# DeltaNet preparation: the triangular inverse kept as compact 32x32 diagonal blocks, with the last level across halves

## The diff under test

The diagonal blocks of the inverse up to 32x32 are stored without the zeros beside them: the tile of the inverse, its transpose and the masked product have 192 columns in place of 384 (`SW` for `GW`). Levels 1 to 4 are products in four 32x32 tiles of the array, one for each quarter of the partitions (24 matmuls in place of 12, each with half the columns). Level 0 is formed by a new product with the unit matrix (`turn_first`), a mask on VectorE and one GpSimd operation, in the transposed layout; a VectorE transposition makes the other. Level 5 takes only the block between the two halves of a chunk: two products of twelve 32x32 matmuls, with ScalarE doing the copies between (`across_in`, `across_out`) and no mask, subtraction or transposition. ScalarE also spreads the diagonal blocks into a full tile `FT` (`diagonal`), which `solve` reads. The core of the diff:

```diff
-                X = sbuf(st, "Xl", [P, 4, GW])
-                DT = sbuf(st, "DT", [P, 3, 2, GW])
+                X = sbuf(st, "Xl", [P, 4, SW])
+                DT = sbuf(st, "DT", [P, 3, 2, SW])
+                FT = sbuf(st, "FT", [P, 2, 2, GW])
...
+                across = lambda r, d: (2 * r + d, 2 * r + 1 - d)
...
+                        def diagonal(G):
+                            for d in range(2):
...
+                                for k in range(4):
+                                    last = nc.scalar.copy(side(FT[part(k), G % 2, d], k % 2), v6(DT[part(k), G % 3, d]))
+                                last.then_inc(diag_done, 1)
+
+                        def across_in(G):
+                            for d in range(2):
+                                c = chain(G, d)
+                                act.wait_ge(x_prod[c], nth(G, LAST))
+                                nc.scalar.copy(X[:, c], psum[:, 4 + c, 0:SW]).then_inc(x5_done, 1)
+
+                        def across_out(G):
+                            for d in range(2):
+                                c = chain(G, d)
+                                act.wait_ge(dt_prod[c], nth(G, LAST))
+                                for r in range(2):
+                                    k, o = across(r, d)
+                                    last = nc.scalar.mul(side(FT[part(k), G % 2, d], 1 - d), v6(psum[part(k), 4 + c, 0:SW]), -1.0)
+                                last.then_inc(ft_done, 1)
...
+                            if a == 0 and G:
+                                diagonal(G - 1)
+                            if a == 1 and G:
+                                across_in(G - 1)
+                                across_out(G - 1)
...
+                        def turn_first(H):
+                            pe.wait_ge(it_done, 2 * H + 2)
+                            for d in range(2):
+                                for m, q in heads:
+                                    for k in range(4):
+                                        last = nc.tensor.matmul(psum[part(k), 2 + d, sub(q, m)], WT[part(k), H, d, piece(q, m, k % 2)],
+                                                                cst("unit")[part(k)], start=True, stop=True)
+                                last.then_inc(l0_prod, 1)
...
                         def lower(G, v):
...
+                                ways = [(k, k) for k in range(4)] if v < LAST else [across(r, d) for r in range(2)]
                                 for m, q in heads:
-                                    for r in range(2):
-                                        b = blk(q, m)
-                                        last = nc.tensor.matmul(psum[half(r), 4 + c, b], WT[half(r), G, d, b], U[half(r), G, d, b], start=True, stop=True)
+                                    for k, o in ways:
+                                        last = nc.tensor.matmul(psum[part(o), 4 + c, sub(q, m)], WT[part(k), G, d, piece(q, m, o % 2)],
+                                                                U[part(k), G, d, sub(q, m)], start=True, stop=True)
                                 last.then_inc(x_prod[c], 1)
...
                         def correct(G, v):
...
                                 for m, q in heads:
-                                    for r in range(2):
-                                        b = blk(q, m)
-                                        last = nc.tensor.matmul(psum[half(r), 4 + c, b], X[half(r), c, b], DT[half(r), G % 3, d, b], start=True, stop=True)
+                                    for k, o in ways:
+                                        last = nc.tensor.matmul(psum[part(k), 4 + c, sub(q, m)], X[part(o), c, sub(q, m)],
+                                                                DT[part(o), G % 3, d, sub(q, m)], start=True, stop=True)
                                 last.then_inc(dt_prod[c], 1)
...
                         for G, a, live in slots:
...
+                            if a == 1 and G + 1 < NT:
+                                turn_first(G + 1)
...
+                        def mask_first(H):
+                            for d in range(2):
+                                lo = d * LAST * SUB
+                                dve.wait_ge(l0_prod, 2 * H + d + 1)
+                                nc.vector.tensor_tensor(v6(U[:, H, d, 0:SW]), v6(psum[:, 2 + d, 0:SW]), b6(cst("level", lo, lo + SUB)), ALU.mult).then_inc(m0_done, 1)
...
                         def update(G, v):
                             for d in range(2):
                                 c = chain(G, d)
-                                dve.wait_ge(dt_prod[c], nth(G, v - 1) + 1)
-                                nc.vector.tensor_tensor(DT[:, G % 3, d], DT[:, G % 3, d], psum[:, 4 + c, 0:GW], ALU.subtract).then_inc(dt_done[c], 1)
-                                if v < LAST:
-                                    dve.wait_ge(dt_done[c], nth(G, v - 1) + 1)
-                                    turn_inverse(G, d)
+                                dve.wait_ge(dt_prod[c], nth(G, v))
+                                nc.vector.tensor_tensor(DT[:, G % 3, d], DT[:, G % 3, d], psum[:, 4 + c, 0:SW], ALU.subtract).then_inc(dt_done[c], 1)
+                                dve.wait_ge(dt_done[c], inner(G, v))
+                                nc.vector.transpose(U[:, G, d, 0:SW], DT[:, G % 3, d]).then_inc(d_done[c], 1)
```

More of the change, by code:

```diff
@@ L48 @@
 CHUNK = 64
+SUB = 32
 NLEV = 6
@@ L84, in shape_constants @@
     parts["half"] = np.concatenate([np.repeat((i[:, None] // CHUNK) == r, P, 1) for r in range(2)], 1)
-    j, n = i[:, None] % CHUNK, np.arange(CHUNK)[None, :]
+    j, n = i[:, None] % SUB, np.arange(SUB)[None, :]
     lev = []
     for d in range(2):
-        for v in range(NLEV):
+        for v in range(NLEV - 1):
             s = 1 << v
@@ L91, in shape_constants @@
     parts["level"] = np.concatenate(lev, 1)
+    parts["unit"] = j == n
+    j, n = i[:, None] % CHUNK, np.arange(CHUNK)[None, :]
     reach = np.concatenate([j <= n, j >= n], 1)
@@ L94, in shape_constants @@
     parts["beyond"] = np.where(reach, 0.0, -BIG)
-    parts["unit"] = j == n
     parts["before"] = i[:, None] < i[None, :]
@@ L1183, in phase_gdn_prepare @@
             GW = GH * CHUNK
+            SW = GH * SUB
             LAST = NLEV - 1
             with st:
-                X = sbuf(st, "Xl", [P, 4, GW])
-                DT = sbuf(st, "DT", [P, 3, 2, GW])
+                X = sbuf(st, "Xl", [P, 4, SW])
+                DT = sbuf(st, "DT", [P, 3, 2, SW])
+                FT = sbuf(st, "FT", [P, 2, 2, GW])
                 kg = sbuf(st, "kg", [P, 2, 2, GW])
@@ L1201, in phase_gdn_prepare @@
                     S("q_turned"), S("q_copied"), S("ko_done"), S("kg_done"))
-                masked, dt1_done, u_prod, wt_prod, u_copied, wt_copied = (
-                    S("masked"), S("dt1_done"), S("u_prod"), S("wt_prod"), S("u_copied"), S("wt_copied"))
+                l0_prod, m0_done, u0_done, dt0_done, u_prod, wt_prod, u_copied, wt_copied = (
+                    S("l0_prod"), S("m0_done"), S("u0_done"), S("dt0_done"), S("u_prod"), S("wt_prod"), S("u_copied"), S("wt_copied"))
+                ft_zeroed, diag_done, x5_done, ft_done = S("ft_zeroed"), S("diag_done"), S("x5_done"), S("ft_done")
                 x_prod, x_done, dt_prod, dt_done, d_done = [
@@ L1208, in phase_gdn_prepare @@
                 nth = lambda G, v: LAST * (G // 2) + v
+                inner = lambda G, v: (LAST - 1) * (G // 2) + v
                 blk = lambda q, m: slice((3 * q + m) * CHUNK, (3 * q + m + 1) * CHUNK)
-                v6 = lambda ap: ap.rearrange("p (b n) -> p b n", n=CHUNK)
-                b6 = lambda ap: ap.unsqueeze(1).to_broadcast([P, GH, CHUNK])
+                sub = lambda q, m: slice((3 * q + m) * SUB, (3 * q + m + 1) * SUB)
+                part = lambda k: slice(SUB * k, SUB * k + SUB)
+                piece = lambda q, m, s: slice((3 * q + m) * CHUNK + SUB * s, (3 * q + m) * CHUNK + SUB * s + SUB)
+                v6 = lambda ap: ap.rearrange("p (b n) -> p b n", n=SUB)
+                b6 = lambda ap: ap.unsqueeze(1).to_broadcast([P, GH, SUB])
+                side = lambda ap, s: ap.rearrange("p (b s n) -> p b s n", s=2, n=SUB)[:, :, s]
+                across = lambda r, d: (2 * r + d, 2 * r + 1 - d)
                 two = lambda ap: ap.rearrange("p (q x) -> p q x", q=2)
@@ L1247, in take_q @@
                                 nc.scalar.copy(QT[:, H, d], psum[:, d, 0:GW]).then_inc(q_copied, 1)
+                        def diagonal(G):
+                            for d in range(2):
+                                if G >= 2:
+                                    act.wait_ge(wt_prod, 2 * (G - 2) + d + 1)
+                                act.wait_ge(ft_zeroed, 1)
+                                act.wait_ge(dt_done[chain(G, d)], inner(G, LAST - 1))
+                                for k in range(4):
[14 more added lines that the diff above has]
```

(76 more changed lines are left out.)

## What the kernel has to compute

```python
lower = jnp.where(strict, jnp.einsum('bhnid,bhnjd->bhnij', k_beta, k) * decay, 0.0)
rhs = jnp.concatenate([v * beta[..., None], k_beta * jnp.exp(gc)[..., None]], axis=-1)
sol = lax.linalg.triangular_solve(jnp.eye(C, dtype=f32) + lower, rhs,
                                  left_side=True, lower=True, unit_diagonal=True)
u, w = sol[..., :dv], sol[..., dv:]
```

## The kernel as it stood

| what | value |
|---|---|
| median of three runs | 3130.24 us |
| the profiled execution: span | 3133.5 us |
| TensorE busy, of the whole span | 2872.8 us (92%) |
| VectorE busy | 1488.8 us (48%) |
| ScalarE busy | 834.4 us (27%) |
| GpSimd busy | 1121.7 us (36%) |
| TensorE busy in one tile's period of the phase, 572.62 to 593.98 us | 21.11 us of 21.36 us |

### Its profile

How to read it: one execution, slowest core, us unless ns; L and a number is a source line. 1 busy time by engine, 2 the same in 40 slices (tenths; PEclk the granted TensorE clock), 3 DMA queues, 4 the chain that set the end, 5 groups by cost and what they waited for, 6 DMA issues and landing times. The chain is left out here.

```text
span 3133.5 us, 58196 instructions
## 1 busy us (share of the span) xinstructions
PE 2872.8 (92%) x20886; PEld 1412.8 (45%) x20887; DVE 1488.8 (48%) x2869; ACT 834.4 (27%) x1553; POOL 1121.7 (36%) x1028
## 2 busy tenths in 40 slices
PE   7999898989999999999988999989889989877896
PEld 3654566864543333333323654658745323222232
DVE  2442644854544444444436443628645434333345
ACT  2232552122212222222225232541122212212222
POOL 0020565431045555555521020556221544433440
PEclk8999999999999999999989999999999999998998
DMA  6100540023449999899959100410135699999946
GB/s 248 57 25 8 192 151 7 4 89 136 164 145 353 365 363 360 335 395 397 361 184 374 54 31 35 166 37 4 70 112 221 245 417 412 406 411 410 408 174 247
DMA packets 121597, 671.65 MB, mean 214 GB/s; under 512 B 25336, under 2 KB 47224, under 8 KB 79552
## 3 DMA queue, kind: packets, MB, share of 16 engines
q1 hardware_dynamic: 78560, 569.33, 46.6%
q0 software_dynamic: 38528, 84.02, 7.3%
q10 hardware_dynamic: 4320, 15.73, 1.3%
HBM read 619.64 MB, written 84.93 MB: 225 GB/s over the span
## 5 line engine op out<-in xcount | busy, mean ns | idle before, releaser
L2387 PE MATMUL psum<-arena 128*64 x1792 | 816.7, 610 | 67.1 <-DVE arena L2483 67.1
L2389 PE MATMUL psum<-arena 128*64 128x512 f32 x1792 | 816.8, 610 | 0.0
L2350 POOL DMA_INDIRECT arena<-h,arena x456 | 523.4, 1148 | 405.2 <-DVE arena L1649 281.8
L2387 PEld LDWEIGHTS psum<-arena 128*64 128x64 f32 x1792 | 241.7, 140 | 553.1 <-issue 553.1
L2409 PE MATMUL psum<-arena 128*64 x896 | 408.1, 599 | 12.2 <-DVE arena L2490 12.2
L828 PE MATMUL psum<-arena 128*128 128x480 f32 (+3 forms) x1088 | 401.6, 526 | 7.1 <-ACT arena L654 4.3
L2411 PE MATMUL psum<-arena 128*64 128x512 f32 x896 | 408.1, 599 | 0.0
L828 PEld LDWEIGHTS psum<-arena 128*128 128x128 f32 x1088 | 208.0, 194 | 180.3 <-issue 167.9
L2439 ACT ACTIVATE arena<-psum 128x256 f32<-128x256 f32 x112 | 42.9, 383 | 899.0 <-PE psum L2389 899.0
L2409 PEld LDWEIGHTS psum<-arena 128*64 128x64 f32 x896 | 123.8, 138 | 270.8 <-issue 270.8
L2451 ACT COPY arena<-arena 128x2048 f32 x114 | 216.9, 1903 | 104.5 <-DMA arena<-in_w_gu 93.1
(11 more groups left out here) (363 smaller groups left out, 3943.7 us busy)
## 6 DMA issues: line engine op xcount, KB each, us to landing
arena<-in_w_gu SPq DMA_DIRECT2D x130, 2048.0 KB, 12.2
arena<-in_w_dn SPq DMA_DIRECT2D x130, 1024.0 KB, 16.9
arena<-in_ada SPq DMA_DIRECT2D x24, 2048.0 KB, 8.8
arena<-y_routed SPq DMA_DIRECT2D x40, 1024.0 KB, 15.4
arena<-in_w_gdn SPq DMA_DIRECT2D x6, 1536.0 KB, 12.4
arena<-in_w_out SPq DMA_DIRECT2D x2, 4096.0 KB, 14.2
arena<-in_w_tok SPq DMA_DIRECT2D x4, 1920.0 KB, 7.7
arena<-h,arena POOLq DMA_INDIRECT x464
```

Of the source, the lines that this page charges most:

```text
L2350: nc.gpsimd.indirect_dma_start(xg[:, u % 2, b], None, h2_quads, bass.IndirectOffsetOnAxis(ap=idx[:, u, b:b + 1], axis=0), bounds_check=QUA ...
L2387: nc.tensor.matmul(psum[half(0), 2 + r, :], xT[:, r, rows_of(k, 0)], W[:, bass.ds(at + k * 2 * DE, 2 * DE)], start=(k == 0), stop=(k == DK ...
L2389: last = nc.tensor.matmul(psum[half(1), 2 + r, :], xT[:, r, rows_of(k, 1)], late_gu[:, k * 2 * DE:(k + 1) * 2 * DE], start=(k == 0), stop= ...
```

## On the chip

Slower: a run takes 4.2% more time than it did.

The changed kernel takes 3263.7 us (median; 3259.73 to 3267.25) against 3132.09 us of the kernel before (median of four runs): a ratio of 1.0416, 95% interval 1.0402 to 1.0431. It is 131.6 us slower, outside the predicted range of 3062 to 3146 us and on the other side of the kernel before. The profiled execution has a span of 3265.4 us.

A forecast was written before the change was run, and what follows sets the result against it. The prediction took TensorE's queue to bound the changed stretch: 4.4 us less per tile, 3 us kept after waits, 36 us in all, giving 3094 us, between 3062 and 3146 us; chance of faster by over 0.3%: 0.62.

The forecast's parts named there:

- TensorE sets the pace where the change acts, VectorE stands close behind: Over 6 tiles in each of 2 layers: per tile of 21.36 us, TensorE is busy 21.11 us, VectorE 17.07 us.
- The price of a pass, estimated at 10 ns: Changed products on TensorE, mostly over four tiles: 10 ns a pass, between half of 15 ns and an unchanged 15 ns.
- 960 passes take 9.6 us, 4.4 us less per tile: TensorE, per tile: 480 passes of about 14.0 us become 960 with half the columns, 9.6 us at 10 ns.
- A pass may cost its issue and not its columns: Changed products on TensorE: at 16 ns 960 passes take 15.4 us, 1.4 us more per tile; chance of slower 0.24.
- VectorE at about 12 us per tile: VectorE per tile, from 17.07 us: operations of 529 to 571 ns go to about 351 ns, last level to ScalarE.
- Waits from the chain through ScalarE: Last level through ScalarE and slots with only two chains: waits cut the 4.4 us gain to 3 us per tile.

## Looking back

### Why the prediction was wrong

The kernel became 4.2% slower, by 131.6 us, because TensorE ran out of instructions. They arrive in packets of 256 records (matmuls and weight loads), where TensorE waits for them one in about 3.5 to 4.0 us, and the change raised the records of one tile from 1279 to 2237. 2237 / 256 is 8.7 packets; at the 3.87 us between packets in the trace after that is 33.8 us, and the period of a tile was measured at 32.4 and 33.3 us, against 21.36 before. The extra packets are 45 in the whole execution, 170 against 125. Of the 11 to 12 us that a tile's period grew, about 1 us is busy time of TensorE; the rest is idle time.

- **"TensorE sets the pace where the change acts, VectorE stands close behind": right.** Before, TensorE was busy 21.11 of 21.36 us per tile. But the supply of its instructions stood close behind too: 5 packets in 21.36 us are one in 4.27 us. The forecast counted the passes only as array time and never as instructions to be brought in, though the records per tile and the instruction queue's packets are in the profile of before.
- **The price of a pass, estimated at 10 ns: right at the full clock alone.** 192 passes in 32x32 tiles took 1.94 us, about 10 ns each, at a granted clock of 1.00. Where it was 0.50, in stretches behind waits, a pass took 15 to 18 ns. The estimate had been taken between two bounds (7.3 and 14.6 us for 960 passes), so that it was met so closely is partly luck.
- **"960 passes take 9.6 us, 4.4 us less per tile": the step that failed.** The sum puts the bringing in of the passes' instructions at nothing. After the change TensorE was idle for 10.2 to 11.5 us of a tile's period, in waits of mostly about 2 us that the profile puts under "issue" (it waited for no engine), up to one in each packet. Its busy time didn't fall by 4.4 us either but rose by about 1 us, to 21.81 and 22.23 us, with the granted clock of a period down from 1.00 to 0.74 and 0.68.
- **"A pass may cost its issue and not its columns", the way named to the other side, at 16 ns and 3146 us: not what made the loss.** Passes did take 15 to 18 ns where the clock was 0.50, and TensorE's busy time rose by nearly what this rival gave; but at the full clock they took 10 ns, and 13 ns with twice the columns. The loss was nine times the 14 us of this rival, because the stream stopped between packets.
- **VectorE at about 12 us per tile: right** (11.5 us), and worth nothing, since VectorE then waited for TensorE.
- **Waits from the chain through ScalarE: not the loss.** With products for three of the six heads alone (the other heads' inverse left at zero) and nearly the same work on VectorE and ScalarE as after the change, a tile took 20.54 us and the kernel 3142.94 us.

What shows the cause is that time followed the number of instructions, down and up, and not the work. Without the product with the unit matrix (192 records per tile fewer, and more work on VectorE) the kernel took 3231.66 us. With the first of each level's two products issued twice (864 records more, nothing else changed) it took 3407.49 us, although TensorE had been idle 10.2 to 11.5 us per tile. These are 3.6 and 3.55 us for each packet less or more, and 3.9 and 3.5 when every kernel is taken against the kernel before as measured beside it. With nearly twice the columns in the same number of products it took 3261.62 us, no more than the 3263.7 us of the change, while the granted clock of a period rose from 0.74 and 0.68 to 0.89. So the fallen clock (1.00 in the kernel before) accompanies the waits and does not set the time. Nor does each packet's end cost a fixed stop: with the longer passes the waits grew shorter, mostly 1.1 to 1.5 us in place of about 2, and where 256 records ran for about 3.8 us (the kernel before with its products in halves) there were no such waits. What stays within 3.45 to 4.0 us is the time from packet to packet.

The Trainium skill, "Runtime: NRT & Kernel Launch", section "Instruction fetch mechanics", says that instruction memory is refilled in blocks of 16 KiB, 256 instructions, while the block before runs, and that this is mostly hidden. The trace agrees on the block (16.4 KB for 256 records). On the hiding it differs: where 256 records run in about 2 us, a wait of about 2 us follows, and here the measurement decides.

Two runs meant as tests of the supply met another limit, and the expectations missed both. With the 64x64 products of the kernel before issued in two halves of 32 columns, the kernel took 3325.44 us with TensorE busy throughout, and with half of these products so issued 3211.46 us: a pass in two alternating 64x64 tiles took 29 ns with 32 columns as with 64. At that price 256 records take about as long as a packet, so these times can't tell the two limits apart. What stays open is why the spacing of packets lies between 3.45 and 4.0 us: it was 3.45 us in runs with a granted clock of 0.89 and of 0.65, so the clock alone doesn't explain it.

### What to carry to other kernels

A product cut into smaller tiles multiplies instructions, and a float32 matmul is four records here (two loads, two passes). Before such a change, divide the records of TensorE in one period by 256 and multiply by 3.5 to 4 us, the spacing measured in these runs: if that exceeds the period hoped for, the gain can't come, however short the passes. In a trace after, waits on "issue" that recur at even distances in the midst of a product, with the instruction queue's packets at the same distances, are the sign.

### What the runs showed that was not expected

- Where TensorE waits for instructions, the pace of their queue hardly depends on what runs: one packet in 3.6 to 3.8 us over 80 us, whether a tile had about 1380 or about 3100 records, with the DMA engines 2% busy.
- At a granted clock of 1.00, a pass in two alternating 64x64 tiles took about 29 ns with 64 moving columns and with 32 (95 loads in 2.87 us, 190 in 5.62 us). In four 32x32 tiles it took about 10 ns with 32 columns, and about 13 ns with 64 (192 loads in 1.94 and in 2.58 us).
- The kernel before was near this limit without a sign of it: at one packet in 4.27 us it shows no recurring waits on issue.
